# A hybrid attention, RG-LRU and ConvFFN layer: Gelu by ScalarE's own function in groups of channel pairs, first taps on ScalarE, flat weight rows, decoding convolution in one view

## The edit

- The ConvFFN's Gelu becomes one activation `Gelu_apprx_tanh` in place, on the tile of taps (ACA, now 5 buffers); the GF tiles go. The product with the other half is done by GpSimd alone, which now writes HT. The factor 0.5 in the constants goes.
- The 22 channel pairs of a block are taken in groups of 4, 4, 4, 4, 3, 3 (first halves, then second halves), and the Gelus of a group run back to back; the last own block keeps groups of one pair.
- The RG-LRU's gate uses the same function, right behind the Sqrt of its pair; VectorE has one product instead of three steps.
- In the RG-LRU's blocks 0 and 1 the first tap and the cast to bfloat16 move from VectorE to ScalarE.
- Weight and table transfers of three dimensions are given as flat rows, the pace of the weight casts is changed, and the decoding convolution runs on one flat view of 102 columns, from which the wanted ones are picked at the end.
- The planner models table sets and other durations, and its priorities are new, so the order on all engines differs.

```diff
-PRI = dict(e=0.012, o=0.061, x=-0.100, k=0.000, q=0.000, r=0.245, r2=0.305, rf=0.234, fo=0.147, fo1=0.168,
-           fu=0.250, fu1=0.480, fd=0.750, fd1=0.240, xl=-0.093, wl=-0.099, dec=6.514, eu=7.641, eu1=0.424, ed=8.347,
-           av=0.018, al=-0.077)
+
+
+
+PRI = dict(rg=0.363, e=-0.029, o=0.061, x=-0.113, k=-0.009, q=0.016, r=0.143, r2=0.292, rf=0.234, fo=0.147,
+           fo1=0.069, fu=0.185, fu1=0.48, fd=0.719, fd1=0.24, xl=-0.467, wl=-0.19, dec=6.509, eu=7.641, eu1=0.423,
+           ed=8.368, av=0.018, al=-0.212)
+EARLY = 2
+
 GC1 = 0.044715
 GC2 = 0.7978845608028654
...
-        t = 1 if func == AF.Sqrt else 2 if func == AF.Ln else 0 if func in (AF.Exp, AF.Tanh) else self.table
-        if t != self.table:
-            self.table = t
-            d += 1.4
-        return self.op(d, 0.09)
+        o = self.op(d, 0.09)
+        o.sets = {AF.Sqrt: (1,), AF.Ln: (2,), AF.Exp: (0,), AF.Tanh: (0, 3), AF.Gelu_apprx_tanh: (3,)}.get(func)
+        return o
...
-RATE = 255e3
+RATE = 243e3
...
+            if it.sets and table not in it.sets:
+                table = it.sets[0]
+                t += 1.4
...
                 line[o] = max(line[o], line[o] + both * 0.5)
-                end = line[e] + 2.0
+                end = line[e] + 2.4
...
     XNP = [sb("XNP%d" % i, [128, D], BF16) for i in range(2)]
-    XNF = sb("XNF", [128, D], BF16)
...
     OT = sb("OT", [128, 4, 512], BF16)
-    ACA = [sb("ACA%d" % i, [128, 512], F32) for i in range(2)]
+    ACA = [sb("ACA%d" % i, [128, 512], F32) for i in range(5)]
     ACB = [sb("ACB%d" % i, [128, 512], F32) for i in range(2)]
-    GF = [sb("GF%d" % i, [128, 512], F32) for i in range(2)]
+    NF = [ACA[i][:].bitcast(BF16) for i in (2, 3, 4)]
+    XNF = NF[2]
...
     FLAG = CST[:, C_FLAG:C_FLAG + 1]
+
+    def flat(ap):
+        return ap.rearrange("p a n -> p (a n)")
...
         for c in range(2):
-            q.e.dma_start(out=wrgx_s[:, c], in_=w_rgx_d[:, c]).then_inc(*L_rgx.mark(c))
+            q.e.dma_start(out=flat(wrgx_s[:, c]), in_=flat(w_rgx_d[:, c])).then_inc(*L_rgx.mark(c))
...
-        q.e.tensor_scalar(out=CST[:, C_FCW + 66:C_FCW + 132], in0=CST[:, C_FCW + 66:C_FCW + 132], scalar1=0.5,
-                          scalar2=None, op0=ALU.mult)
-        q.e.tensor_scalar(out=CST[:, C_FCB + 22:C_FCB + 44], in0=CST[:, C_FCB + 22:C_FCB + 44], scalar1=0.5,
-                          scalar2=None, op0=ALU.mult)
...
+    def up_order(sizes):
+        out, j0 = [], 0
+        for n_ in sizes:
+            out += [(j_, s_) for s_ in range(2) for j_ in range(j0, j0 + n_)]
+            j0 += n_
+        return out
+
+    GROUPS = [(4, 4, 4, 4, 3, 3)] * (NOWN - 1) + [(1,) * NPAIR]
+    UPO = [up_order(x) for x in GROUPS]
+
     CASTS = ([("o", n_, c_) for n_ in range(4) for c_ in range(2)] +
-             [("u", j_, s_) for j_ in range(NPAIR) for s_ in range(2)] +
+             [("u", j_, s_) for j_, s_ in UPO[0]] +
              [("d", n_, c_) for n_ in range(4) for c_ in range(6)])
...
     def W_gp(q):
         for i, x in enumerate(CASTS):
-            t = 2 + i // 2 if i < 16 else 10 + (i - 16) // 4
+            t = 2 + i // 1 if i < 8 else 8 + (i - 8) // 4
             q.wait_ge(*X_act.at("sq", t))
             if i >= 16:
...
                 q.wait_ge(*L_rgx.at(c))
-                q.e.dma_start(out=WR[i % 3][:], in_=wrgx_s[:, c]).then_inc(*L_wr.mark(i))
+                q.e.dma_start(out=flat(WR[i % 3][:]), in_=flat(wrgx_s[:, c])).then_inc(*L_wr.mark(i))
...
     def Rs_sp(q):
@@ -1289,6 +1306,20 @@
                 for c in (2 * cp, 2 * cp + 1):
                     n = 4 * b + c
                     A, V, U = RA[:, c % 2, 0:N], RV[:, c % 2, 0:N], RX[:, c % 2, 0:N]
+                    if b < EARLY:
+                        if n:
+                            q.wait_ge(*R_dve.at("v0", n - 1))
+                        q.wait_ge(*R_act.at("rx", n))
+                        q.wait_ge(*R_pool.at("hi", n))
+                        q.e.activation(out=XC[:], in_=RX[:, c % 2, 0:512], func=AF.Identity,
+                                       scale=CST[:, C_RGW + c * 4:C_RGW + c * 4 + 1],
+                                       bias=CST[:, C_RGB + c:C_RGB + c + 1]).then_inc(*R_act.mark("t0", n))
+                        yield r_pri(b, c, 0.1)
+                        q.wait_ge(*R_dve.at("t", n, 3))
+                        if n:
+                            q.wait_ge(*R_pe.at("i", n - 1))
+                        q.e.copy(out=XCB[:], in_=XC[:]).then_inc(*R_act.mark("xcb", n))
+                        yield r_pri(b, c, 0.15)
...
                     yield r_pri(b, c, 0.4)
                 m = 4 * b + 2 * cp + 1
                 q.wait_ge(*R_dve.at("mq", m))
+                if b % 2:
+                    for n in (m - 1, m):
+                        if n >= 6:
+                            q.wait_ge(*R_dve.at("cat", n - 2 if cp else n - 6))
+                        q.wait_ge(*R_pe.at("w", WRI["g", b, n % 4]))
                 q.e.activation(out=RX[:, :, 0:N], in_=RX[:, :, 0:N], func=AF.Sqrt,
                                bias=CON[:, 0:1]).then_inc(*R_act.mark("sr", m))
-                yield r_pri(b, 2 * cp, 0.5)
                 if b % 2:
                     for n in (m - 1, m):
-                        if n >= 10:
-                            q.wait_ge(*R_dve.at("cat", n - 2 if cp else n - 6))
-                        q.wait_ge(*R_pe.at("w", WRI["g", b, n % 4]))
-                        q.e.activation(out=GS[n % 2][:], in_=PS[banks.of("rg", n)], func=AF.Square
-                                       ).then_inc(*R_act.mark("gs", n))
-                        yield r_pri(b, 2 * cp, 0.8)
-                    for n in (m - 1, m):
-                        q.wait_ge(*R_dve.at("g1", n))
-                        q.e.activation(out=GS[n % 2][:], in_=GS[n % 2][:], func=AF.Tanh,
-                                       scale=GC1 * GC2).then_inc(*R_act.mark("gt", n))
-                        yield r_pri(b, 2 * cp, 0.9)
+                        q.e.activation(out=GS[n % 2][:], in_=PS[banks.of("rg", n)], func=AF.Gelu_apprx_tanh
+                                       ).then_inc(*R_act.mark("gg", n))
+                yield r_pri(b, 2 * cp, 0.5)
         q.wait_ge(*R_dve.at("v0", 67))
...
                 for c in (2 * cp, 2 * cp + 1):
                     n = 4 * b + c
                     x = XC[:, 0:N].rearrange("p (g l) -> p g l", g=nseg)
-                    q.wait_ge(*R_act.at("rx", n))
-                    q.wait_ge(*R_pool.at("hi", n))
-                    if n:
+                    w = CST[:, C_RGW + c * 4:C_RGW + c * 4 + 4]
+                    if b >= EARLY:
+                        q.wait_ge(*R_act.at("rx", n))
+                        q.wait_ge(*R_pool.at("hi", n))
                         q.wait_ge(*R_dve.at("v0", n - 1))
-                    w = CST[:, C_RGW + c * 4:C_RGW + c * 4 + 4]
-                    q.e.tensor_scalar(out=x, in0=r_x(c, b)[:, :, 0:L], scalar1=w[:, 0:1],
-                                      scalar2=CST[:, C_RGB + c:C_RGB + c + 1], op0=ALU.mult,
-                                      op1=ALU.add).then_inc(*R_dve.mark("t", n, 0))
-                    yield r_pri(b, c, 0.1)
+                        q.e.tensor_scalar(out=x, in0=r_x(c, b)[:, :, 0:L], scalar1=w[:, 0:1],
+                                          scalar2=CST[:, C_RGB + c:C_RGB + c + 1], op0=ALU.mult,
+                                          op1=ALU.add).then_inc(*R_dve.mark("t", n, 0))
+                        yield r_pri(b, c, 0.1)
                     for j in range(1, 4):
-                        q.wait_ge(*R_dve.at("t", n, j - 1))
+                        q.wait_ge(*(R_act.at("t0", n) if b < EARLY and j == 1 else R_dve.at("t", n, j - 1)))
                         q.e.scalar_tensor_tensor(out=x, in0=r_x(c, b)[:, :, j:j + L], scalar=w[:, j:j + 1], in1=x,
                                                  op0=ALU.mult, op1=ALU.add).then_inc(*R_dve.mark("t", n, j))
                         yield r_pri(b, c, 0.1)
-                    q.wait_ge(*R_dve.at("t", n, 3))
-                    if n:
+                    if b >= EARLY:
+                        q.wait_ge(*R_dve.at("t", n, 3))
                         q.wait_ge(*R_pe.at("i", n - 1))
-                    q.e.tensor_copy(out=XCB[:, 0:N], in_=XC[:, 0:N]).then_inc(*R_dve.mark("xcb", n))
-                    yield r_pri(b, c, 0.15)
+                        q.e.tensor_copy(out=XCB[:, 0:N], in_=XC[:, 0:N]).then_inc(*R_dve.mark("xcb", n))
+                        yield r_pri(b, c, 0.15)
                     q.wait_ge(*R_act.at("ti", n))
                     q.e.scalar_tensor_tensor(out=RV[:, c % 2, 0:N], in0=RV[:, c % 2, 0:N], scalar=1.0, in1=XC[:, 0:N],
...
                 for c in (2 * cp, 2 * cp + 1):
                     n = 4 * b + c
-                    g = GS[n % 2][:]
-                    q.wait_ge(*R_act.at("gs", n))
-                    q.e.scalar_tensor_tensor(out=g, in0=g, scalar=1.0 / GC1, in1=PS[banks.of("rg", n)], op0=ALU.add,
```

(248 more changed lines are left out.)

40 lines of the change are left out of this document (17 added, 23 removed).

## The computation

```python
def causal_dwconv(x, buf, w, b):
    width = w.shape[0]
    t = x.shape[1]
    xp = jnp.concatenate([buf.astype(x.dtype), x], axis=1)
    out = b
    for k in range(width):
        out = out + xp[:, k:k + t] * w[k]
    return out, xp[:, xp.shape[1] - (width - 1):]

def layer(x, pos, past_ckv, past_krope, past_pos, h0, rg_buf, ff_buf, p):
    ...
    xn = rmsnorm(x, norm_mix_g)
    proj = xn @ w_in                       # c_q, c_kv, k_rope, rg_x, rg_gate
    ...
    o_lat = mla_attend(q_lat, q_rope, all_ckv, all_krope, pos, k_pos)   # block-causal softmax, 8 heads
    o_mla = jnp.einsum("bthr,rhv->bthv", o_lat, w_uv).reshape(b, t, MLA_WIDTH)

    xc, new_rg_buf = causal_dwconv(rg_x, rg_buf, w_rg_conv, b_rg_conv)   # 4 taps, 512 channels
    ...
    r = jax.nn.sigmoid(...)
    i = jax.nn.sigmoid(...)
    log_a = -RG_C * r * jax.nn.softplus(-rg_lambda)
    a = jnp.exp(log_a)
    u = jnp.sqrt(-jnp.expm1(2.0 * log_a)) * (i * xc)
    h = linear_scan(a, u, h0)
    o_rg = h * jax.nn.gelu(rg_gate)

    x = x + jnp.concatenate([o_mla, o_rg], axis=-1) @ w_out

    up = rmsnorm(x, norm_ffn_g) @ w_ffn_up             # (B,T,2*2816)
    upc, new_ff_buf = causal_dwconv(up, ff_buf, w_ffn_conv, b_ffn_conv)  # 3 taps
    x = x + (jax.nn.gelu(upc[..., :FF_DIM]) * upc[..., FF_DIM:]) @ w_ffn_down
```

## The kernel as it stood

| | before |
|---|---|
| time, median of 3 runs | 2775.67 us (2774.83 to 2777.96) |
| profiled execution, its own time | 2794.59 us |
| its span, slowest core (7) | 2793.5 us (cores 2752.4 to 2793.5) |
| TensorE busy | 2467.1 us (88%) |
| ScalarE busy | 2116.2 us (76%) |
| VectorE busy | 1873.1 us (67%) |
| GpSimd busy | 725.8 us (26%) |
| DMA | 463.21 MB, mean 166 GB/s |
| chain that ended last | TensorE 67%, DMA 9%, ScalarE 7%, issue 7%, VectorE 6%, GpSimd 3% |
| softmax exponentials (L1591, ScalarE) | 1108.8 us, x1152 |
| Square of the ConvFFN's Gelu (L1966, ScalarE) | 111.6 us, x176 |

### One profiled run, no edit

How to read it: one execution, slowest core, us unless ns; L and a number is a source line. 1 busy time by engine, 2 the same in 40 slices (tenths; PEclk the granted TensorE clock), 3 DMA queues, 4 the chain that set the end, 5 groups by cost and what they waited for, 6 DMA issues and landing times.

```text
span 2793.5 us, 71257 instructions; the slowest of 8 cores (2752.4 to 2793.5 us)
## 1 busy us (share of the span) xinstructions
PE 2467.1 (88%) x22440; PEld 1526.8 (55%) x22440; DVE 1873.1 (67%) x3391; ACT 2116.2 (76%) x3140; POOL 725.8 (26%) x1363
## 2 busy tenths in 40 slices
PE   3556777999999999999999999999999999999796
PEld 2323433565456645664566645665457666657545
DVE  2566669877976698558765586555765556576784
ACT  2456557768876898788977999779997889987452
POOL 4434313422231223122222222122221122221232
PEclk9789889999999999999999999999999999999998
DMA  9999955767556656574557555575555776677754
GB/s 163 168 160 172 162 139 119 195 162 200 153 148 172 185 152 174 151 208 128 157 163 198 161 154 165 140 208 152 138 141 152 189 170 152 140 213 211 217 175 125
DMA packets 292740, 463.21 MB, mean 166 GB/s; under 512 B 47580, under 2 KB 131356, under 8 KB 291672
## 3 DMA queue, kind: packets, MB, share of 16 engines
q1 hardware_dynamic: 274376, 429.70, 56.4%
q0 software_dynamic: 18000, 28.94, 8.4%
HBM read 438.81 MB, written 70.13 MB: 182 GB/s over the span
## 4 chain that ended last, share of the span: by engine, by line
PE 67%; DMA 9%; ACT 7%; issue 7%; DVE 6%; POOL 3%; SPq 2%; DVEq 0%; ACTq 0%; POOLq 0%
PE PSA L1877 16%; PE PSA L1896 10%; PE PSA L1580 8%; PE PSA L1658 8%; PE PSA L1581 7%; PE PSA L1855 3%; ACT PT L1591 3%; PE PSA L1495 3%; DMA XT<-xp 3%; DMA WR<-wrgx_s 2%; PE PSA L996 2%; DMA vs_s<-VX 2%; DMA CKVB<-cckv 1%; PE PSA L1196 1%; POOL ACB L1979 1%
## 5 line engine op out<-in xcount | busy, mean ns | idle before, releaser
L1591 ACT ACTIVATE PT<-PSA 128x1024 bf16<-128x1024 f32 (+2 forms) x1152 | 1108.8, 994 | 226.6 <-PE PSA L1581 194.9
L1877 PE MATMUL PSA<-XN2T,WF 128*128 128x512 bf16 x2816 | 685.2, 386 | 19.9 <-DVE ACA L1951 6.3
L1580 PE MATMUL PSA<-QT,KX 128*128 128x512 bf16 (+1 forms) x1152 | 439.1, 381 | 100.8 <-ACT PT L1591 89.4
L1658 PEld LDWEIGHTS PSA<-VS,PT 128*128 128x128 bf16 x8832 | 401.6, 98 | 229.9 <-issue 55.8
L1658 PE MATMUL PSA<-VS,PT 128*128 128x65 bf16 x8832 | 436.4, 194 | 24.7 <-DVE PT L1600 12.4
L1979 POOL TENSOR_TENSOR ACB<-ACB,ACA 128x512 f32<-128x512 f32 x176 | 259.4, 1474 | 666.0 <-DVE ACB L1951 584.3
L1581 PE MATMUL PSA<-QT,KX 128*128 128x512 bf16 (+2 forms) x1152 | 432.1, 375 | 0.0
L1877 PEld LDWEIGHTS PSA<-XN2T,WF 128*128 128x128 bf16 x2816 | 259.1, 99 | 304.4 <-issue 72.5
L1896 PE MATMUL PSA<-WF,HT 128*128 128x256 bf16 x2816 | 352.4, 275 | 9.3 <-DVE HT L1999 7.7
L1896 PEld LDWEIGHTS PSA<-WF,HT 128*128 128x128 bf16 x2816 | 268.5, 99 | 59.4 <-issue 11.6
L1580 PEld LDWEIGHTS PSA<-QT,KX 128*128 128x128 bf16 x1152 | 113.3, 98 | 204.5 <-issue 155.9
(11 more groups left out here) (323 smaller groups left out, 3792.1 us busy)
## 6 DMA issues: line engine op xcount, KB each, us to landing
WF<-wup_s SPq DMA_DIRECT2D x352, 256.0 KB, 3.0
WF<-wdn_s SPq DMA_DIRECT2D x160, 256.0 KB, 3.2
VS<-vs_s SPq DMA_DIRECT2D x288, 132.0 KB, 3.2
KX<-kn_s SPq DMA_DIRECT2D x288, 128.0 KB, 3.3
KX<-kr_s SPq DMA_DIRECT2D x288, 128.0 KB, 3.7
XT<-xp SPq DMA_DIRECT2D x64, 512.0 KB, 9.0
WR<-wrgx_s SPq DMA_DIRECT2D x68, 256.0 KB, 4.6
WF<-wout_s SPq DMA_DIRECT2D x64, 256.0 KB, 4.9
```

The lines of the kernel that those rows point to most:

```text
L1580: q.e.matmul(PSP[p][:, 0:n0], KX[i % 3][:, tt * 128:(tt + 1) * 128], QT[:, h, l0:512], start=True, stop=True)
L1591: q.e.activation(out=PT[m % 3][:, 0:n0 + n1], in_=PSP[banks.of("s", k, h, u)][:, 0:n0 + n1], func=AF.Exp, scale=SCALE).then_inc(*A_act.mar ...
L1658: e = q.e.matmul(PS[a][:, s * 128:s * 128 + 65], PT[m % 3][:, o + s * 128 - l:o + s * 128 - l + 128], VS[i % 3][:, 2 * u % 8 + x, 0:65], s ...
L1877: i = q.e.matmul(PS[p], WF[w % 5][:, c * 128:(c + 1) * 128], XN2T[:, c, :], start=c == 0, stop=c == 7)
```

## Measured

The edit cost 1.3% of the run time.

The change makes the kernel slower. Its ratio to the kernel before is 1.0129, 95% interval 1.0077 to 1.0181; measured a second time beside other runs it is 1.0090, interval 1.0061 to 1.0119, or some 25 to 36 us. (The median of the first five executions, 2878.03 us, includes three in which one die ran at a lower clock; the ratios leave such executions out.) The profiled execution took 2822.39 us. The forecast of 2748 us went the wrong way.

The account below looks back on a forecast made before the run. TensorE was taken as the limit in the steady stage, loads in the early one; gains of 10 (softmax wait), 5 (other middle waits), 8 (early) and 5 us (last block, decoding taps) sum to 28 us: 2748 us, between 2702 and 2788.

Parts of the forecast that it names:

- The count of loads: Table loads added: two for each of 42 groups, one at each of 16 gate steps, 100 times 1.283 us, 128 us.
- a sum of ScalarE that stays near 2,120 us: ScalarE's whole busy time: Square and Tanh passes go, a Gelu pass and table loads come, so about 2,120 us.
- 10 us of gain in TensorE's wait for the softmax: Middle of the kernel: of 89 us that TensorE idles waiting for the softmax, 10 us were to go.
- the way in which the time ends slower: Gelu groups with two loads (5.1 us) hold up softmax and TensorE: 1 us at 42 groups, 2818 us; slower 0.18.
- VectorE's relief: VectorE falls from 1,873 to about 1,560 us, little of it on the path; 5 us in other middle waits.
- the forecast of 28 us: Sum of all gains claimed over the whole kernel, 28 us, giving 2748 us.
- The early part: 210 to 350 us and before: later weight casts and earlier input loads fill some of TensorE's idle time, 8 us.
- The last block: End of the kernel: the last block's shorter chain and the merged decoding taps together give 5 us.
- The flat rows: Weight and table transfers given as flat rows: taken for nothing.

## Looking back

### Why the prediction was wrong

**What decided it.** The main cause of the slowdown is the 100 table loads of 1.283 us that ScalarE makes when it goes from the softmax's exponential (or the gate's Sqrt) to the Gelu function and back. With Tanh in the Gelu's place (the layer's output is then another one, and only the time is of use), in the identical order of instructions on every engine, the loads fall from 170 to 70 and the ratio to the kernel before falls from 1.0090 to 0.9944 (40 us); with the priorities, first taps and cast pace of the kernel before, the same replacement takes it from 1.0050 to 0.9834 (60 us). Those 40 and 60 us exceed the whole slowdown of 25 us (36 us by the first measurement, against which the 40 us would be 51). The Tanh pass takes as long as the Gelu pass (627 and 620 ns), and the matmul that reads the other values takes 273 ns either way, so nothing that the traces show but the loads separates these pairs. In both, most of the price is seen at the groups: TensorE's idle time around the 42 groups of Gelu passes falls from 41 to 16 us on a core, and from 57 to 20 us. The second cause is the new priorities, first taps and cast pace, which together cost 11 us beside the loads and 30 us without them. The Trainium skill says, in the page ScalarE: Activation LUTs, section Table sets: the hidden batching unit, that calls should be batched by table set and not by function; this trace agrees, with 100 more loads for a kernel that has one pass less per pair.

**The count of loads was right, their price was not.** The prediction counted 100 more loads and 128 us, and a sum of ScalarE that stays near 2,120 us; the trace has exactly 100 more, and 2,143 us. The failing step came next: from a ScalarE that gets no lighter it counted 10 us of gain in TensorE's wait for the softmax, so it priced the loads at nothing where TensorE waits; measured, they cost 40 us or more. ScalarE's sum does not explain the outcome: from 1500 to 2500 us it is even less busy than before (878 against 890 us, mean of the cores). Its work became lumpier. Before, Square and Tanh passes of 0.64 us lay between exponentials; now 4 Gelu passes and 2 loads keep the exponentials away for 4.8 us, and TensorE, in its fixed order, has other work for only part of that. Its wait for the softmax from 1500 to 2500 us went from 24 to 37 us (mean of the cores), and at one of the heavier groups it waited 2.62 us and then ran 7 us at a mean granted clock of 0.54. The prediction had named this as the way in which the time ends slower, with 1 us at each of 42 groups and no gain elsewhere; the idle time around a group is 0.98 us, of which 0.39 us stay when the loads go. So the mechanism and its size were on paper, and the error was to leave it out of the sum and to give a slower kernel a chance of 0.18. That the long stretch and not the added 128 us of ScalarE makes the wait is argued from these rows; the runs with Tanh take both away at once.

**VectorE's relief was not tested by itself.** The prediction held that little of VectorE's lighter load, 282 us in the end, lies on the path, and what the changed kernel gained from it can't be seen beside the loads. (VectorE came to 1,591 us where about 1,560 were forecast.) With Tanh in the Gelu's place and the priorities, first taps and cast pace of before, ScalarE is 116 us and VectorE 279 us lighter than in the kernel before, and the kernel takes 0.9834 of its time, 46 us less. How these 46 us divide between ScalarE and VectorE no run shows; the forecast of 28 us was for a ScalarE as heavy as before, so this kernel does not confirm it.

**The early part was forecast with the wrong sign.** Later weight casts and earlier loads of input tiles were to give 8 us. TensorE did 17 us less in the first 490 us (303 against 320), although the DMA engines were less busy. With the casts paced as before, tile 12 was squared (the first step on a tile) at 166 us again instead of 127 us, the longest wait of ScalarE for a tile from 100 to 250 us fell from 22 to 12 us (mean of the cores), and TensorE did 308 us of work. The new pace let tiles 9 to 13 in early, tile 13 at 153 us against 178 us before. But it ties one cast to each of the tiles 2 to 8 and then lets nine go with tile 9, and on the slowest core GpSimd issues 13 casts of 256 KB from 124 to 137 us:

```profile
123.83 2.53 POOL L625 DMA_DIRECT2D wup_s<-w_up  x5
...
131.49 0.54 POOL L625 DMA_DIRECT2D wup_s<-w_up  x1
...
134.04 3.41 POOL L625 DMA_DIRECT2D wup_s<-w_up  x7 [0.24 <-issue]
```

The load of tile 13 was issued among them, at 127 us, and landed at 163 us. That the casts held it up is likely and not shown, as the run with the old pace also changed the planner's order. In ScalarE's fixed order the square of tile 13 stands in front of evictions that TensorE needs, so the load of one tile stops both:

```profile
ACT XNP L651 <- DMA XT<-xp: 35.4, 3, 29.4
...
PE PSA L1231 <- ACT VX L790: 28.5, 1, 28.5
```

These are ScalarE's and TensorE's waits in the kernel after from 100 to 250 us; the third number is the longest. The idea that four residual loads issued at 129 us were what delayed tile 13 was tried and fell: with them moved behind later loads, TensorE was still busy 303 us and the tile was squared at 155 us instead of 153 us. Taking back the new priorities, first taps and cast pace together gave 4 thousandths of the time (11 us, within the intervals) beside the table loads and 30 us without them. Priorities act over the whole span, so this is no price of the early part alone; without the loads about half of the 30 us, 14 us of TensorE's work, stands in the first 490 us. Why less of it shows beside the loads, and how the early loss divides among the priorities, the taps moved to ScalarE and the planner's durations stays open.

**What held.** The last block was to give 5 us: TensorE's named waits after 2500 us fell by 12 us (28 to 16, mean of the cores). The flat rows were taken for nothing: the transfers are made of the same packets but for 11 in the queue that loads instructions, as the DMA lines of the two pages show, first before, then after. No run takes either of the two back alone.

```profile
DMA packets 292740, 463.21 MB, mean 166 GB/s; under 512 B 47580, under 2 KB 131356, under 8 KB 291672
```

```profile
DMA packets 292729, 463.12 MB, mean 164 GB/s; under 512 B 47580, under 2 KB 131356, under 8 KB 291672
```

### What to carry to other kernels

An engine's sum says what it can't be faster than, not when its results come: when work on an in-order engine that feeds the bottleneck is regrouped, price the longest stretch that it now keeps its main product away, and look at whether the bottleneck has that much other work in its fixed order. A function from another table set costs a load on each way, so a formula with one pass more inside the set that the softmax already holds can be the cheaper one; running the same order with a function of the resident set in its place, whose output is another one, measures that price directly. A change of how background transfers are paced is felt where an in-order engine has a load's consumer standing in front of others' work.
